# Single-core transformer blocks: transposes and value products spread between the products of a weight chunk

## The chip, the cores and the metric

One core of one Trainium2 chip. The metric is device time in microseconds (us) of one execution of the whole program; lower is better. The kernel is one launch with all weights read from HBM once (588 MB read in the profiled execution).

## What is computed

Two transformer blocks of depth 1 on 256 tokens of width 2048, all in float32, one after the other:

```python
# first block
xn = rms_norm(h, attn_norm_gain); proj = xn @ w_in            # 2048 x 6160
fox_o = forgetting_attention(fq, fk, fv, fg + forget_bias)    # 16 heads of 64
dil_o = dilated_attention(rope(dq), rope(dk), dv)             # 16 heads of 64
h = h + concat(rms_norm(fox_o), rms_norm(dil_o)) @ w_out
h = h + peer(rms_norm(h), ...)     # 16384 experts: gelu(x @ down) * gates, then @ up
h = rms_norm(h, final_norm_gain)
# second block
proj = rmsnorm(x) @ w_in_2                                    # 2048 x 5136
out_a = swa_sink_attention(...)    # 12 heads, window 128, learned sinks
out_b = gla_chunked(...)           # 4 heads of gated linear attention
out_c = stick_breaking_attention(...)   # 8 heads
x = x + concat(rmsnorm(out_a), rmsnorm(out_b) * silu(br), rmsnorm(out_c)) @ w_out_2
x = x + square(relu(rmsnorm(x) @ w_mlp_in_2)) @ w_mlp_out_2   # width 8192
out = rmsnorm(x, norm_final_2)
```

## The kernel before

The kernel is written engine by engine, with semaphores by hand. Its backbone on TensorE is a stream of weight chunks. A chunk is 256 rows of a weight matrix by up to 512 columns. For each chunk SyncE loads it (L402), ScalarE writes its high part (`split_hi`, L566), VectorE its low part (`split_lo`, L571), and TensorE issues twelve products: for each of two row halves `kk` and two token tiles `t`, high x high, high x low and low x high (L1610 to L1612 in `chunk`, L1761 to L1763 in `part`). A ring of four chunks (RING) lies between the engines, and the last product of a chunk raises `chunk_used`. Eight chunks (SUB) make a block of columns, accumulated in PSUM banks 0 to 3; banks 4 to 7 are left for the rest.

The rest of TensorE's work are short jobs, all written into the same instruction stream. Where a job stands is set by hand, in lists of chunk numbers; ScalarE and VectorE have their part of it in the same lists, LEAD = 4 chunks later, because they run ahead by the ring.

- `x_turn` (L1676) and `x_turn2` (L1935) transpose the activations, four 128 x 128 tiles for each pair of row tiles, for the next projection; ScalarE and VectorE copy them out into high and low parts (L624, L1046, L840, L1338). Places: XTURN_AT and XTURN2.
- For each pair of attention heads: `turn_pair` / `turn_swa` / `turn_sb` transpose Q and K (four tiles into bank 4), the scores follow one chunk later, `turn_pair_p` (L1731) transposes the probabilities (six tiles into banks 4 and 5) three chunks later, `pv_pair` / `pv_swa` / `pv_sb` multiply them with V (six products of 64 columns) five or eight chunks later. The dilated heads have six products more with a matrix of ones (2 columns) for the sums, L1747 to L1749. Places: PAIR_AT, SWA_AT, SB_AT.
- `turn_pq` (L1843) transposes the queries of the expert layer.
- `turn_back` (L1869) transposes hidden blocks of the expert layer, read back from HBM by GpSimd (L530), and `turn_hidden` (L1625) those of the last layer: eight tiles each.

Each of these functions first waits on its semaphores, then issues all its instructions, and the last one raises the semaphore of the job. It is called after the twelve products of a chunk. A transpose is `pe.transpose`: the tile is the stationary operand and the identity matrix is streamed. A product of two float32 operands appears as two instructions in the trace; a product of the weight stream or a transpose as one.

Of the kernel before, what the change touches and what calls it, by code (L numbers as in the profile page):

```python
# [26 lines left out]
P = 128  # L27
S = 256
NT = S // P
# [134 lines left out]
def build(nc, a, out):  # L164

    ctx = ExitStack()
    with ctx:
# [1430 lines left out]
        def _(pe):  # L1598
            mm = pe.matmul

            def chunk(B, parity, c, n, hi, lo):
                pe.wait_ge(lo_made, SUB * B + c + 1)
                for kk in range(2):
                    k = 2 * c + kk
                    wh = w_hi[:, c % RING, kk * n:kk * n + n]
                    wl = w_lo[:, c % RING, kk * n:kk * n + n]
                    for t in range(NT):
                        o = ps[:, bank(parity, t), 0:n]
                        xh, xl = hi[:, k, t * P:t * P + P], lo[:, k, t * P:t * P + P]
# [40 lines left out]
            def x_turn(j):  # L1650

                if j < 8:
                    pe.wait_ge(x_loaded[j // 2], 16)
                    src = h
                elif j < 16:
                    pe.wait_ge(head_out, (8, 10, 12, 14, 16)[max(j - 11, 0)])
                    src = mix
                else:
                    pe.wait_ge(added_out, 5 + (j - 16) // 2)
                    src = h  # L1660
# [12 lines left out]
                for kk in range(2):  # L1673
                    k = 2 * (j % 8) + kk
                    for t in range(NT):
                        last = pe.transpose(ps[:, XTURN_BANK[j], kk * S + t * P:kk * S + t * P + P], src[:, t, k * P:k * P + P], ident)  # L1676
                last.then_inc(x_turned, 1)
# [5 lines left out]
            def turn_pair(n, turns):  # L1683

                q, k, _ = pair_cols(n)
                if n < FOX_PAIRS:
                    pe.wait_ge(copied_out, drained(q, q + P - 1, k, k + P - 1))
                else:
                    pe.wait_ge(roped, 1 if n < 10 else 2 if n == 10 else 3)
                if n:  # L1690
                    pe.wait_ge(p_copied, n)
                pe.wait_ge(x_lo_made, turns)
                for m, at in enumerate((q, k)):
                    for t in range(NT):
                        last = pe.transpose(ps[:, 4, m * S + t * P:m * S + t * P + P], proj1[:, t, at:at + P], ident)
                last.then_inc(qk_turned, 1)
# [26 lines left out]
            def turn_pair_p(n, turns):  # L1723

                pe.wait_ge(exp_made, n + 1)
                pe.wait_ge(x_lo_made, turns)
                if n:
                    pe.wait_ge(head_out, n)
                for j in range(2):
                    for b in range(3):  # L1730
                        last = pe.transpose(ps[:, 4 + j, b * P:b * P + P], prob[:, j, b * P:b * P + P], ident)  # L1731
                last.then_inc(p_turned, 1)

            def pv_pair(n):

                pe.wait_ge(p_copied, n + 1)
                v = pair_cols(n)[2]
                pe.wait_ge(copied_out, drained(v, v + P - 1))
                for j in range(2):
                    o, pT = ps[:, 5, P * j:P * j + P], probT[:, j]  # L1740
                    v0, v1 = (proj1[:, t, v + HD * j:v + HD * j + HD] for t in range(NT))
                    mm(o[:, 0:HD], pT[:, 0:P], v0, start=True, stop=True)
                    mm(o[:, HD:2 * HD], pT[:, P:2 * P], v0, start=True, stop=False)
                    last = mm(o[:, HD:2 * HD], pT[:, 2 * P:3 * P], v1, start=False, stop=True)
                    if n >= FOX_PAIRS:
                        o, ones = ps[:, 5, S + 4 * j:S + 4 * j + 4], KC1(K_ONES, 2)
                        mm(o[:, 0:2], pT[:, 0:P], ones, start=True, stop=True)  # L1747
                        mm(o[:, 2:4], pT[:, P:2 * P], ones, start=True, stop=False)
                        last = mm(o[:, 2:4], pT[:, 2 * P:3 * P], ones, start=False, stop=True)  # L1749
                last.then_inc(pv_made, 1)  # L1750

            def part(s, name, b, c, parity, n, hi, lo, first, last_c):

                pe.wait_ge(lo_made, s + 1)
                for kk in range(2):
                    k = 2 * c + kk
                    wh, wl = w_hi[:, s % RING, kk * n:kk * n + n], w_lo[:, s % RING, kk * n:kk * n + n]
                    for t in range(NT):
                        o = ps[:, bank(parity, t), 0:n]
                        xh, xl = hi[:, k, t * P:t * P + P], lo[:, k, t * P:t * P + P]  # L1760
                        mm(o, xh, wh, start=(c == first and kk == 0), stop=False)  # L1761
                        mm(o, xh, wl, start=False, stop=False)  # L1762
                        last = mm(o, xl, wh, start=False, stop=(c == last_c and kk == 1))  # L1763
                last.then_inc(chunk_used, 1)
# [5 lines left out]
            x_turn(0)  # L1770
            x_turn(1)
            for s, (name, b, c) in enumerate(SEQ):
                if name == "in1":
# [5 lines left out]
                    part(s, name, b, c, i % 2, N1, x_hi, x_lo, 0, 7)  # L1779
                elif name == "out1":  # L1780
# [8 lines left out]
                    if c < 4:  # L1789
                        part(s, name, b, c, b % 2, WIDE, a_hi, a_lo, 0, 3)  # L1790
                    else:
                        part(s, name, b, c, b % 2, WIDE, x_hi, x_lo, 4, 7)
                else:
# [7 lines left out]
                    part(s, name, b, c, b % 2, WIDE, x_hi, x_lo, 0, 7)  # L1801
                turns = 2 + sum(at < s for at in XTURN_AT[2:])
# [16 lines left out]
                for n, at in enumerate(PAIR_AT):  # L1819
                    if s == at + 5:  # L1820
                        pv_pair(n)
                    if s == at:
                        turn_pair(n, turns)
                    if s == at + 1:
                        score_pair(n)
                    if s == at + 3:
                        turn_pair_p(n, turns)
                for j, at in enumerate(XTURN_AT):
                    if s == at:
                        x_turn(j)  # L1830
# [4 lines left out]
            def turn_pq(g):  # L1835

                pe.wait_ge(copied_out, c0 - 1 if g < 6 else c0)
# [354 lines left out]
```

## Time and profile before

| | |
|---|---|
| Median of 3 runs | 3116.03 us (3115.39 to 3116.09) |
| The profiled execution | 3111.83 us, its span 3110.0 us |
| TensorE products busy | 3073.7 us, 99% of the span |
| TensorE weight loads busy | 2609.2 us, 84% |
| VectorE, ScalarE, GpSimd busy | 1773.8, 1464.2, 638.3 us |
| Mean share of the DMA engines | 0.57 on the main queue |

Busy time of TensorE is modelled from pipelined products that overlap one another, so what an instruction costs is read from the distances between starts. The row PEld shows the weight load of each product. The trace is of one execution.

### The profile page before, as it was taken

What the parts mean: (1) busy time and instruction counts of PE and PEld (TensorE: products, weight loads), DVE (VectorE), ACT (ScalarE), POOL (GpSimd) and SP (SyncE); (2) the same over time, 40 slices, a digit from 0 to 9 for tenths busy, and PEclk for the clock granted to TensorE, in tenths of its full rate; (3) what the DMA queues carried; (4) which work ended last, traced back from release to release, by engine and by line L of the source; (5) the groups of instructions that cost most, each with busy time, mean ns of one, the idle gap of its engine ahead of it and who ended that gap; (6) DMA issues with size and microseconds to landing.
All of it is one profiled execution on the core that took longest, in us unless ns stands there. A gap on an engine that the chain in (4) does not pass through costs nothing. (4 is left out here: it accounts for less than half of the span.)

```text
span 3110.0 us, 40502 instructions
## 1 busy us (share of the span) xinstructions
PE 3073.7 (99%) x14724; PEld 2609.2 (84%) x14724; DVE 1773.8 (57%) x2339; ACT 1464.2 (47%) x1822; POOL 638.3 (21%) x455
## 2 busy tenths in 40 slices
PE   8999999999999999999999999999999999999998
PEld 7999888888888888888888888899888888888886
DVE  5445554689864444565565556645776454545444
ACT  5444454554544444444444444554565444444453
POOL 3110000088888887000000000000000000000000
PEclk9999999999999999999999999999999999999999
DMA  6764467688888778777776775654446666666664
GB/s 217 244 203 135 136 202 253 194 217 217 216 218 221 214 219 249 272 238 239 238 230 212 226 250 182 190 181 147 127 140 186 187 191 189 189 190 187 191 186 148
DMA packets 215975, 627.60 MB, mean 202 GB/s; under 512 B 58139, under 2 KB 58789, under 8 KB 215472
## 3 DMA queue, kind: packets, MB, share of 16 engines
q1 hardware_dynamic: 156544, 549.79, 56.8%
q0 software_dynamic: 54464, 59.30, 7.7%
q10 hardware_dynamic: 4848, 16.94, 1.4%
q8 instruction: 73, 1.20, 0.2%
q14 instruction: 46, 0.38, 0.0%
HBM read 587.78 MB, written 38.14 MB: 201 GB/s over the span
## 5 line engine op out<-in xcount | busy, mean ns | idle before, releaser
L571 DVE TENSOR_TENSOR w_lo<-raw,w_hi 128x1024 fp32r<-128x1024 f32 (+2 forms) x1072 | 1280.0, 1196 | 1167.5 <-ACT w_hi L566 1164.7
L566 ACT ACTIVATE w_hi<-raw 128x1024 fp32r<-128x1024 f32 (+2 forms) x1072 | 1106.6, 1034 | 1342.0 <-PE ps L1612 1034.0
L1610 PE MATMUL ps<-w_hi,a_hi 128*128 128x512 f32 x1536 | 601.4, 392 | 0.0
L1612 PE MATMUL ps<-w_hi,a_lo 128*128 128x512 f32 x1536 | 598.1, 389 | 0.0
L1611 PE MATMUL ps<-w_lo,a_hi 128*128 128x512 f32 x1536 | 597.8, 389 | 0.0
L1610 PE MATMUL ps<-w_hi,x_hi 128*128 128x512 f32 x1504 | 587.3, 390 | 0.0
L1612 PE MATMUL ps<-w_hi,x_lo 128*128 128x512 f32 x1504 | 585.4, 389 | 0.0
L1611 PE MATMUL ps<-w_lo,x_hi 128*128 128x512 f32 x1504 | 585.2, 389 | 0.0
L468 POOL DMA_INDIRECT gates<-srch x256 | 518.4, 2025 | 151.3 <-issue 77.5
L1761 PE MATMUL ps<-w_hi,x_hi 128*128 128x440 f32 (+2 forms) x1184 | 450.4, 380 | 2.4 <-DVE x_lo L1046 2.4
L1763 PE MATMUL ps<-w_hi,x_lo 128*128 128x440 f32 (+2 forms) x1184 | 438.1, 370 | 0.0
L1762 PE MATMUL ps<-w_lo,x_hi 128*128 128x440 f32 (+2 forms) x1184 | 437.9, 370 | 0.0
L1612 PEld LDWEIGHTS ps<-w_hi,a_lo 128*128 128x128 f32 x1536 | 288.3, 188 | 60.2
L1611 PEld LDWEIGHTS ps<-w_lo,a_hi 128*128 128x128 f32 x1536 | 288.5, 188 | 58.6
L1610 PEld LDWEIGHTS ps<-w_hi,a_hi 128*128 128x128 f32 x1536 | 288.4, 188 | 58.5
L1612 PEld LDWEIGHTS ps<-w_hi,x_lo 128*128 128x128 f32 x1504 | 282.3, 188 | 58.9
L1611 PEld LDWEIGHTS ps<-w_lo,x_hi 128*128 128x128 f32 x1504 | 282.4, 188 | 58.0
L1610 PEld LDWEIGHTS ps<-w_hi,x_hi 128*128 128x128 f32 x1504 | 282.4, 188 | 57.9
L1761 PEld LDWEIGHTS ps<-w_hi,x_hi 128*128 128x128 f32 x1184 | 223.8, 189 | 27.1 <-DVE x_lo L1046 3.1
L1763 PEld LDWEIGHTS ps<-w_hi,x_lo 128*128 128x128 f32 x1184 | 223.2, 189 | 22.2
L1762 PEld LDWEIGHTS ps<-w_lo,x_hi 128*128 128x128 f32 x1184 | 224.1, 189 | 20.3
L530 POOL DMA_DIRECT2D big<-hid_rows x32 | 17.7, 555 | 475.0 <-PE ps L1869 471.6
(336 smaller groups left out, 1714.3 us busy)
## 6 DMA issues: line engine op xcount, KB each, us to landing
raw<-in_peer_down SPq DMA_DIRECT2D x256, 512.0 KB
raw<-in_peer_up SPq DMA_DIRECT2D x256, 512.0 KB
raw<-in_w_mlp_in SPq DMA_DIRECT2D x128, 512.0 KB
raw<-in_w_mlp_out SPq DMA_DIRECT2D x128, 512.0 KB
raw<-in_w_in SPq DMA_DIRECT2D x112, 440.0 KB
raw<-in_w_in SPq DMA_DIRECT2D x96, 428.0 KB
raw<-in_w_out SPq DMA_DIRECT2D x64, 512.0 KB
gates<-zero POOLq DMA_DIRECT2D x32, 512.0 KB, 4.8
```

Source lines behind the costliest of these rows:

```text
L468: nc.gpsimd.indirect_dma_start(tables[t], bass.IndirectOffsetOnAxis(ap=slot_at[:, t, slot:slot + 1].bitcast(U32), axis=0), slot_gate[:, t, ...
L530: pool.dma_start(hid_ring[:, buf].rearrange("p t n -> p (t n)"), hid_rows[n]).then_inc(reloaded[buf], 16)
L566: act.activation(w_hi[:, c % RING, 0:2 * n], raw[:, c % RING, 0:2 * n], ACT.Copy).then_inc(hi_made, 1)
L571: nc.vector.tensor_tensor(w_lo[:, c % RING, 0:2 * n], raw[:, c % RING, 0:2 * n], w_hi[:, c % RING, 0:2 * n].bitcast(F32), ALU.subtract).th ...
L1610: mm(o, xh, wh, start=(k == 0), stop=False)
L1611: mm(o, xh, wl, start=False, stop=False)
L1612: last = mm(o, xl, wh, start=False, stop=(k == KT - 1))
L1761: mm(o, xh, wh, start=(c == first and kk == 0), stop=False)
L1762: mm(o, xh, wl, start=False, stop=False)
L1763: last = mm(o, xl, wh, start=False, stop=(c == last_c and kk == 1))
```

## The change

Each of the jobs named above becomes a function of a position `m` and issues one instruction (for a float32 product, one call) at each position. `chunk` and `part` take a function `between` and call it after each of their twelve products, with m = 0 to 11. A job waits on its semaphores at its position 0. So after the change a transpose or a short product stands behind one product of the weight stream and ahead of the next.

Jobs of attention pairs, `turn_pq` and `x_turn2` / `x_turn` move from behind chunk s into chunk s + 1, at positions 0 and up; `x_turn` with 8 <= j < 16 and `x_turn2` up to chunk 116 go to positions 6 to 9. The eight transposes of `turn_back` and of `turn_hidden` go to positions 4 to 11 of the chunk behind which they stood; the last turn of a round in `turn_hidden` goes to positions 4 to 11 of chunk 3 of block 4, from the start of chunk 4. `chunk_used` is raised by the twelfth product as before, ahead of what stands at position 11. The scores, the sums of the stick-breaking heads, the linear attention and the first eight activation transposes stay in groups. ScalarE, VectorE, GpSimd and SyncE are not changed.

```diff
-            def chunk(B, parity, c, n, hi, lo):
+            def chunk(B, parity, c, n, hi, lo, between=None):
 ...
                         xh, xl = hi[:, k, t * P:t * P + P], lo[:, k, t * P:t * P + P]
+                        m = 6 * kk + 3 * t
                         mm(o, xh, wh, start=(k == 0), stop=False)
+                        if between:
+                            between(m)
                         mm(o, xh, wl, start=False, stop=False)
+                        if between:
+                            between(m + 1)
                         last = mm(o, xl, wh, start=False, stop=(k == KT - 1))
-                last.then_inc(chunk_used, 1)
+                        if m == 9:
+                            last.then_inc(chunk_used, 1)
+                        if between:
+                            between(m + 2)
 ...
-                def turn_hidden(r, i):
-                    pe.wait_ge(copied_out, acts + 4 * r + i + 1)
-                    free = h0 + 4 * r + i - 1
-                    if not static(free) or free > 0:
-                        pe.wait_ge(hid_lo, free)
-                    for jj in range(4):
-                        for t in range(NT):
-                            last = pe.transpose(ps[:, 4 + 2 * (i % 2) + jj // 2, (jj % 2) * S + t * P:(jj % 2) * S + t * P + P],
-                                                hid[:, t, jj * P:jj * P + P], ident)
-                    last.then_inc(hid_turned, 1)
+                def turn_hidden(r, i, m):
+
+                    if m == 0:
+                        pe.wait_ge(copied_out, acts + 4 * r + i + 1)
+                        free = h0 + 4 * r + i - 1
+                        if not static(free) or free > 0:
+                            pe.wait_ge(hid_lo, free)
+                    if 0 <= m < 8:
+                        jj, t = divmod(m, NT)
+                        ins = pe.transpose(ps[:, 4 + 2 * (i % 2) + jj // 2, (jj % 2) * S + t * P:(jj % 2) * S + t * P + P],
+                                           hid[:, t, jj * P:jj * P + P], ident)
+                        if m == 7:
+                            ins.then_inc(hid_turned, 1)
 ...
-                                if c == 4:
-                                    turn_hidden(r, 3)
                                 pe.wait_ge(hid_lo, h0 + 4 * r + c // 2 + 1)
-                            chunk(b0 + 8 * r + i, i % 2, c, WIDE, x_hi if i < 4 else a_hi, x_lo if i < 4 else a_lo)
-                        if 1 <= i < 4:
-                            turn_hidden(r, i - 1)
+
+                            def between(m, i=i, c=c):
+                                if i in (1, 2, 3) and c == 7:
+                                    turn_hidden(r, i - 1, m - 4)
+                                if i == 4 and c == 3:
+                                    turn_hidden(r, 3, m - 4)
+                            chunk(b0 + 8 * r + i, i % 2, c, WIDE, x_hi if i < 4 else a_hi, x_lo if i < 4 else a_lo, between)
 ...
+            def pv_pair(n, m):
+
                 v = pair_cols(n)[2]
-                pe.wait_ge(copied_out, drained(v, v + P - 1))
 ...
+                if m == 0:
+                    pe.wait_ge(p_copied, n + 1)
+                    pe.wait_ge(copied_out, drained(v, v + P - 1))
+                if m < 6:
+                    j, b = divmod(m, 3)
+                    at = v + HD * j
+                    q0 = P * j + HD * min(b, 1)
+                    ins = mm(ps[:, 5, q0:q0 + HD], probT[:, j, P * b:P * b + P], proj1[:, b // 2, at:at + HD],
+                             start=(b < 2), stop=(b != 1))
+                    if m == 5 and n < FOX_PAIRS:
+                        ins.then_inc(pv_made, 1)
+                elif n >= FOX_PAIRS:
+                    j, b = divmod(m - 6, 3)
+                    q0 = S + 4 * j + 2 * min(b, 1)
+                    ins = mm(ps[:, 5, q0:q0 + 2], probT[:, j, P * b:P * b + P], KC1(K_ONES, 2), start=(b < 2), stop=(b != 1))
+                    if m == 11:
+                        ins.then_inc(pv_made, 1)
 ...
+            def beside1(s):
+
+                turns = 2 + sum(at < s - 1 for at in XTURN_AT[2:])
+
+                def between(m):
+                    for n, at in enumerate(PAIR_AT):
+                        if s - 1 == at + 5:
+                            pv_pair(n, m)
+                        if s - 1 == at:
+                            turn_pair(n, turns, m)
+                        if s - 1 == at + 3:
+                            turn_pair_p(n, turns, m)
+                    for j, at in enumerate(XTURN_AT):
+                        if s - 1 == at and j >= 8:
+                            x_turn(j, m if j >= 16 else m - 6)
+                return between
 ...
+                        def between(m, i=i, c=c):
+                            if i == 3 and fill_next and c % 2:
+                                turn_back(nu + 1 if up else nu, c // 2, m - 4)
+                            if beside:
+                                beside(SUB * i + c, m)
 ...
+            def beside2(s):
+
+                turns = 24 + sum(x[0] < s - 1 for x in XTURN2)
+
+                def between(m):
+                    for n, at in enumerate(SWA_AT):
+                        if s - 1 == at + 5:
+                            pv_swa(n, m)
+                        if s - 1 == at:
+                            turn_swa(n, turns, m)
+                        if s - 1 == at + 3:
+                            turn_pair_p(PAIRS + n, turns, m)
+                    for n, at in enumerate(SB_AT):
+                        if s - 1 == at + 8:
+                            pv_sb(n, m)
+                        if s - 1 == at:
+                            turn_sb(n, turns, m)
+                    x_turn2(s - 1, m if s > 116 else m - 6)
+                return between
```

## Rows read from the trace of the kernel before

**Rows 1.** The page: TensorE's busy time, and its granted clock in 40 slices.
```profile
PE 3073.7 (99%) x14724; PEld 2609.2 (84%) x14724; DVE 1773.8 (57%) x2339; ACT 1464.2 (47%) x1822; POOL 638.3 (21%) x455
...
PEclk9999999999999999999999999999999999999999
```

**Rows 2.** Groups by line and form, TensorE: xcount | busy us, mean ns | idle.
```profile
L1869 PE MATMUL ps<-fix,big 128*128 128x128 f32 x256 | 33.1, 272 | 0.0
...
L1731 PE MATMUL ps<-fix,big 128*128 128x128 f32 x132 | 18.8, 280 | 6.8 <-DVE big L1471 4.4 <-ACT hs L910 2.3
L1625 PE MATMUL ps<-fix,big 128*128 128x128 f32 x128 | 16.6, 272 | 0.0
L1743 PE MATMUL ps<-big 128*128 128x64 f32 x64 | 12.4, 275 | 0.0
...
L1748 PE MATMUL ps<-kc,big 128*128 128x2 f32 x32 | 5.8, 251 | 0.0
```

**Rows 3.** Timeline of TensorE, undisturbed stretch: start us, duration us, what.
```profile
2439.87 0.39 PE L1610 MATMUL ps<-w_hi,x_hi 128*128 128x512 f32 x1
...
2445.99 0.39 PE L1610 MATMUL ps<-w_hi,x_hi 128*128 128x512 f32 x1
```

**Rows 4.** Timeline of TensorE around a group of eight transposes.
```profile
2429.91 0.39 PE L1612 MATMUL ps<-w_hi,x_lo 128*128 128x512 f32 x1
2430.15 1.03 PE L1625 MATMUL ps<-fix,big 128*128 128x128 f32 x8
...
2431.71 0.39 PE L1610 MATMUL ps<-w_hi,x_hi 128*128 128x512 f32 x1
```

**Rows 5.** Timeline of the weight loads at the end of that group.
```profile
2430.91 0.19 PEld L1610 LDWEIGHTS ps<-w_hi,x_hi 128*128 128x128 f32 x1
2431.02 0.19 PEld L1611 LDWEIGHTS ps<-w_lo,x_hi 128*128 128x128 f32 x1
```

**Rows 6.** Timeline of TensorE around the twelve instructions of a value product.
```profile
126.27 0.36 PE L1763 MATMUL ps<-w_hi,x_lo 128*128 128x440 f32 x1
...
128.01 0.36 PE L1762 MATMUL ps<-w_lo,x_hi 128*128 128x440 f32 x1
```

**Rows 7.** Timeline of TensorE, sum products of a dilated pair.
```profile
279.57 0.36 PE L1748 MATMUL ps<-kc,big 128*128 128x2 f32 x2
279.79 0.36 PE L1749 MATMUL ps<-kc,big 128*128 128x2 f32 x2
```

**Rows 8.** Timeline of TensorE behind another group of eight, products 2 to 10.
```profile
2453.91 0.39 PE L1611 MATMUL ps<-w_lo,x_hi 128*128 128x512 f32 x1
...
2455.76 0.39 PE L1610 MATMUL ps<-w_hi,x_hi 128*128 128x512 f32 x1
```

**Rows 9.** Waits of TensorE: us in total, times, longest us.
```profile
PE ps L1731 <- DVE big L1471: 4.4, 1, 4.4
PE ps L2080 <- issue: 3.0, 1, 3.0
```

**Rows 10.** Timeline of all engines ahead of the first stick-breaking sum.
```profile
2260.32 0.60 PE L1935 MATMUL ps<-fix,big 128*128 128x128 f32 x4
...
2261.40 0.82 ACT L840 ACTIVATE x_hi<-ps,gT 128x256 fp32r<-128x256 f32 x2
...
2264.27 0.84 ACT L968 ACTIVATE big<-big 128x768 f32<-128x768 f32 x1
...
2270.79 0.87 DVE L1338 SCALAR_TENSOR_TENSOR x_lo<-ps,gT,x_hi 128x256 fp32r<-128x256 f32 x2
...
2271.76 0.77 PE L2080 MATMUL ps<-k_end,kc 128*128 128x128 f32 x2 [2.96 <-issue]
```

**Rows 11.** Timeline around a turn of P and its copy, all engines.
```profile
216.38 0.82 PE L1731 MATMUL ps<-fix,big 128*128 128x128 f32 x6
216.60 1.08 DVE L571 TENSOR_TENSOR w_lo<-raw,w_hi 128x880 fp32r<-128x880 f32 x1 [2.06 <-ACT w_hi L566]
...
217.59 0.95 DVE L1133 COPY big<-ps 128x768 f32<-128x768 f32 x1
```

More of the change, by code:

```diff
@@ L1681, in pair_cols, with turn_pair @@
                     DQ + P * (n - FOX_PAIRS), DK + P * (n - FOX_PAIRS), DV + P * (n - FOX_PAIRS))
-            def turn_pair(n, turns):
+            def turn_pair(n, turns, m):
                 q, k, _ = pair_cols(n)
[L1686 to L1696, printed above, removed]
+                if m == 0:
+                    if n < FOX_PAIRS:
+                        pe.wait_ge(copied_out, drained(q, q + P - 1, k, k + P - 1))
+                    else:
+                        pe.wait_ge(roped, 1 if n < 10 else 2 if n == 10 else 3)
+                    if n:
+                        pe.wait_ge(p_copied, n)
+                    pe.wait_ge(x_lo_made, turns)
+                if m < 4:
+                    at, t = (q, k)[m // NT], m % NT
+                    ins = pe.transpose(ps[:, 4, m * P:m * P + P], proj1[:, t, at:at + P], ident)
+                    if m == 3:
+                        ins.then_inc(qk_turned, 1)
             def score_pair(n):
@@ L1752, in part, with turn_pair_p @@
-            def part(s, name, b, c, parity, n, hi, lo, first, last_c):
+            def turn_pair_p(n, turns, m):
+                if m == 0:
+                    pe.wait_ge(exp_made, n + 1)
+                    pe.wait_ge(x_lo_made, turns)
+                    if n:
+                        pe.wait_ge(head_out, n)
+                if m < 6:
+                    j, b = divmod(m, 3)
+                    ins = pe.transpose(ps[:, 4 + j, b * P:b * P + P], prob[:, j, b * P:b * P + P], ident)
+                    if m == 5:
+                        ins.then_inc(p_turned, 1)
@@ L1754, in part @@
+            def part(s, name, b, c, parity, n, hi, lo, first, last_c, between):
                 pe.wait_ge(lo_made, s + 1)
@@ L1769, in _ @@
             pe.transpose(ps[:, 7, 0:48], grow, ident[0:48, 0:48]).then_inc(gT_turned, 1)
-            x_turn(0)
-            x_turn(1)
+            for j in range(2):
+                for m in range(4):
+                    x_turn(j, m)
+            def beside1(s):
[12 more added lines that the diff above has]
+                return between
             for s, (name, b, c) in enumerate(SEQ):
@@ L1778, in _ @@
                         pe.wait_ge(x_lo_made, c + 1)
[L1779 removed]
+                    part(s, name, b, c, i % 2, N1, x_hi, x_lo, 0, 7, beside1(s))
                 elif name == "out1":
@@ L1800, in _ @@
                         pe.wait_ge(x_lo_made, 16 + c + 1)
-                    part(s, name, b, c, b % 2, WIDE, x_hi, x_lo, 0, 7)
-                turns = 2 + sum(at < s for at in XTURN_AT[2:])
+                    part(s, name, b, c, b % 2, WIDE, x_hi, x_lo, 0, 7, beside1(s))
                 if s == 12:
@@ L1819, in _, with turn_pq @@
                 for n, at in enumerate(PAIR_AT):
[L1820 to L1823, printed above, removed]
                     if s == at + 1:
                         score_pair(n)
[L1826 to L1827 removed]
                 for j, at in enumerate(XTURN_AT):
[L1829 to L1830 removed]
+                    if s == at and j < 8:
+                        for m in range(4):
+                            x_turn(j, m)
             b0, c0, d0, _ = sections["peer"]
[L1835 to L1844 removed]
+            def turn_pq(g, m):
+                if m == 0:
+                    pe.wait_ge(copied_out, c0 - 1 if g < 6 else c0)
+                    if g >= 2:
+                        pe.wait_ge(pq_copied, g - 1)
+                if m < 4:
+                    at, t = 2 * g + m // NT, m % NT
+                    ins = pe.transpose(ps[:, 4 + g % 2, m * P:m * P + P], pq[:, t, at * P:at * P + P], ident)
+                    if m == 3:
+                        ins.then_inc(pq_turned, 1)
             def key_scores(n):
@@ L1931, in x_turn2 @@
-                    pe.wait_ge(x_lo_made, 24 + j - (1 if j >= 1 and XTURN2[j - 1][2] != bank_ else 0))
-                    for kk in range(2):
-                        k = 2 * g + kk
-                        for t in range(NT):
-                            last = pe.transpose(ps[:, bank_, kk * S + t * P:kk * S + t * P + P], src[:, t, k * P:k * P + P], ident)
-                    last.then_inc(x_turned, 1)
-            def open2(pos):
-                x_turn2(pos - 32)
-            phase(True, 8, 7, True, False, open2)
+                    if m == 0:
+                        x_turn2_waits(s, j, g, bank_)
@@ L1944, in gla, with open2 @@
+            def open2(pos, m):
+                x_turn2(pos - 33, m)
+            phase(True, 8, 7, True, False, beside=open2)
             def gla(pos):
```

261 lines of the change are left out of this document (118 added, 143 removed).

## Prediction
> **What bounds the kernel now.** I read the page first: TensorE is busy 99% of the span at full granted clock, so only its own time, or a wait of it, can move the end [rows 1]. Then the groups of instructions by line and form, for the counts of what is moved [rows 2]; then the timeline of TensorE and of its weight loads, because the busy column overlaps instructions and only distances between starts show what one costs; last the waits. Words: W is a product of the weight stream (440, 428 or 512 columns), T a transpose, V one instruction of a value product, S one of a sum product (an f32 product is two instructions each). A W of 512 starts every 0.2267 us in an undisturbed stretch: 6.12 us for 27 of them [rows 3].
>
> **How many are moved.** T: 256 + 132 + 128 by three rows [rows 2], and by the code 64 (`x_turn` from j = 8), 96 (`x_turn2`), 64 (`turn_pair`), 32 (`turn_pq`), 24 (`turn_swa`), 16 (`turn_sb`): 812. V: three lines of 64 as the one shown, plus 12 for each of 6 window and 4 stick-breaking pairs: 312. S: three lines of 32: 96. Of the T, 584 go behind W of 512 columns, 228 behind narrower ones. They stand in 144 groups. No instruction is removed or added; only neighbours change.
>
> **What one T costs in its group.** From the last W ahead of a group of eight to the fourth W behind it are 1.80 us [rows 4]. Four of these are W: 4 x 0.2267 = 0.907. The rest, 0.893, is 0.112 us for each T. The loads say why. The load for the W behind begins at 2430.91, when the last T begins, and 0.76 us after the first T: 0.76 / 7 = 0.109 from T to T. The next load begins 0.11 later, when that W really starts [rows 5]. So one load runs ahead, for the next instruction alone, and it begins when the product ahead of it begins.
>
> **What V and S cost.** From the last W of 440 columns (0.20 us) to the second one behind twelve V are 1.74 us: (1.74 - 0.40) / 12 = 0.112 each [rows 6]. S has only 2 columns to stream and still starts every 0.11 us: two take 0.22 [rows 7]. So S and V are held by the weight load of the next instruction, not by their columns.
>
> **What the change makes of it.** Let an instruction cost the longer of its own streaming and the load for the next.
> - V and S: behind a W their own load is hidden, but the load of the W behind them, or of their second half, starts only when they start, and takes the same 0.112. In the group each exposes its successor's load; interleaved it exposes the W's. Change: 0.
> - T: its neighbour behind is now a W (0.112, rounded up from the 0.11 of [rows 5], as V shows it) where it was mostly another T (0.109). 812 - 144 = 668 T x 0.003 = 2.0 us more.
> - W between T: behind a group the pitch isn't 0.2267 at once. In one place the next eight intervals take 1.85 us, 0.231 each [rows 8]. I can't name the cause; interleaved, each W of 512 has a T at its side and should stay so. 584 x 0.0046 = 2.7 us. The bounds are 0 (the disturbance belongs to the group's end) and 0.009 each (twice the mean, were each W disturbed from both its sides), 5.3 us. I take the mean since the stretch of [rows 8] is the nearest to the new order.
> - The same beside V: 5 pairs of 12 products and 4 of 6 behind W of 512, 84 x 0.0046 = 0.4 us, bounds 0 and 0.8.
>
> The Trainium skill speaks for a gain here ("TensorE: Matmul & The Clock Gate", section "Step-by-step: what each phase is for"): weight loads are pulled ahead of products in flight, so the next tile's weights load while this tile's product runs. Taken for every load, short products beside long ones would expose none, which is rival 2. The trace agrees with the pull-ahead itself, but for a single load, and then the load behind the short product stays in view.
>
> **Waits.** TensorE waits 4.4 us for one probability turn and 3.0 us ahead of a stick-breaking sum [rows 9]. The first comes from DVE being late, so it shrinks only by the one W (0.2 us) now issued ahead of the wait; a shorter wait of the same kind likewise: -0.4 us. The other: `x_turn2` entries 90 to 93 are moved to the second half of the following chunk, some 2 us later. ACT's copy at 2261.40 had its data since 2260.9 (turn at 2260.32, 0.60 long) and would start about 1.5 us later; behind it on ACT stand the exp and ln of the pair (the last from 2264.27), behind those DVE's logs, splits and the copy of 2270.79, after which the sum starts at 2271.76 [rows 10]. Nothing in this chain is idle long enough to absorb it: +1.5 us, bounds 0 and 1.6.
> Bank 4: TensorE turns P (0.82 us), DVE copies it (0.95 us), then the next pair's turn uses the bank [rows 11]. The turn of P now ends behind the sixth W of its chunk and the next turn begins behind the first W of the next: 7 W x 0.20 = 1.4 us, against 0.95 and about 0.2 of handing over. Cover 0.25 us, so 0. The hidden blocks' turns, 384 of the 812, still end behind the twelfth W of the same chunk (or eight W earlier, for the fourth block of a round), so ACT, DVE, POOL's reload of `hid_ring` and its DMA see no later time. `chunk_used` of such a chunk comes up to 7 x 0.112 = 0.8 us later than before, which delays ACT's split and SP's load for a ring of four chunks (over 10 us): 0. DVE waits longer for `pv_made` (up to a chunk and its V, about 5 us for a dilated pair) with `split_lo` of a chunk queued behind, which TensorE needs three chunks on: 0.
>
> Sum: 2.0 + 2.7 + 0.4 - 0.4 + 1.5 = 6.2 us. The profiled execution took 3111.8 us (span 3110.0 and 1.8 around it), so it becomes 3118.0. The median of the runs is 3116.0, 4.2 above it; the same step on it gives 3122.2, and I say 3122.
>
> **Rivals.**
> 1. My forecast, no cover gained and small losses, 3117 to 3126: the low end is 2.0 - 0.4 us and no more, the high end 2.0 + 5.3 + 0.8 + 1.6.
> 2. Loads are hidden on both sides: a short product beside a W costs its streaming alone. If T's 0.109 is streaming, T gains nothing to speak of, V with half the columns (64) streams half of that, 0.055, and gains 0.057, S gains all of its 0.11: 312 x 0.057 + 96 x 0.11 = 17.8 + 10.6 = 28 us, 3088. If T's 0.109 is a load too, its 128 columns would stream in 0.053 at 2.4 GHz (an estimate from the clock of [rows 1]), and 812 x 0.056 = 45 us more are gained: 3043. Against it: at 2430.91 the load waited for the last T, though the queue had it [rows 5].
> 3. A new wait, slower: the 0.25 us of cover at bank 4 isn't there, since DVE holds its copy of P behind a `split_lo` that waits for ACT, as at 217.59, where the copy starts only when the 1.08 us split ends [rows 11]. It decides when DVE starts the copy more than 0.25 us late. Thirteen pairs follow one another by four chunks; at 0.5 to 1 us each this is 6 to 13 us on top: 3128 to 3135. For it: all 16 + 6 pairs pass this place, and the slack halves (from 12 W to 7). Against it: the turn itself comes later too, when the split is over.
> 4. The change does nothing: if the disturbance of W is absent and the ACT chain has slack, what is left is 2 us, 3118. It is inside the first case.
>
> **Chances.** Forecast 0.72, rival 2 0.14, rival 3 0.14. A measurement of this kernel can tell about 0.2% from no change, 6.2 us, so the limits are 3109.8 and 3122.3. My forecast lies at the upper limit, and its low end is more solid than its high end (a mean pitch was taken for every W): 0.43 within, 0.29 above. Faster 0.14, same 0.43, slower 0.43. The range leaves out rival 2 and the far part of rival 3: 3112 to 3132. The likeliest case's own range is 3117 to 3126.
>
> **What would show it.** In the timeline of the changed kernel: the load of the W behind a T starts with that T and the W starts 0.11 later (right), or that load lies ahead of the T (rival 2). W, T, W, T takes 0.231 + 0.112 = 0.343 us a pair; 0.339 would mean no disturbance, under 0.335 a gain. A chunk of twelve W with eight T should take 12 x 0.2267 + 8 x 0.117 = 3.66 us. In the waits: new rows for the turn lines on DVE's copy of P decide rival 3; the wait ahead of the first stick-breaking sum should be 4.5 us. Wrong altogether: a chunk with eight turns under 3.57 us (T at its streaming alone, 0.107), or TensorE's waits beyond 35 us (now about 24).

## The result, and the profile after

| | before | after |
|---|---|---|
| Median on the same chip | 3115.23 us (3112.54 to 3116.09) | 3123.23 us (3122.88 to 3125.03) |
| Ratio, 95% interval | | 1.0029 (1.0018 to 1.0039) |
| The profiled execution | 3111.83 us, span 3110.0 | 3124.74 us, span 3122.9 |

The kernel is slower by 0.29%, some 9 us (5.6 to 12). The two profiled executions lie 12.9 us apart, more than the medians (8.0): the one of before was 3.4 us under its median here, the one of after 1.5 above. The forecast of 3122 us holds, its rivals don't. Part of this is luck: the sum has errors both ways that nearly cancel, which the traces show.

The page of after, TensorE's busy time and clock (beside [rows 1]):

```profile
PE 3081.4 (99%) x14724; PEld 2594.3 (83%) x14724; DVE 1780.2 (57%) x2339; ACT 1466.3 (47%) x1822; POOL 636.6 (20%) x455
...
PEclk9999999999999999999999999999999999999999
```

Same number of instructions, 7.7 us more of busy products. The timeline of TensorE in a chunk with eight transposes (beside [rows 3, 4]):

```profile
2440.26 0.39 PE L1614 MATMUL ps<-w_lo,x_hi 128*128 128x512 f32 x1
2440.49 0.27 PE L1635 MATMUL ps<-fix,big 128*128 128x128 f32 x1
2440.52 0.48 PE L1617 MATMUL ps<-w_hi,x_lo 128*128 128x512 f32 x1
2440.84 0.27 PE L1635 MATMUL ps<-fix,big 128*128 128x128 f32 x1
2440.86 0.48 PE L1611 MATMUL ps<-w_hi,x_hi 128*128 128x512 f32 x1
...
2442.56 0.27 PE L1635 MATMUL ps<-fix,big 128*128 128x128 f32 x1
```

And its weight loads (beside [rows 5]):

```profile
2440.49 0.19 PEld L1617 LDWEIGHTS ps<-w_hi,x_lo 128*128 128x128 f32 x1
2440.62 0.15 PEld L1635 LDWEIGHTS ps<-fix,big 128*128 128x128 f32 x1
2440.84 0.19 PEld L1611 LDWEIGHTS ps<-w_hi,x_hi 128*128 128x128 f32 x1
```

The load of a W starts with the transpose ahead of it (2440.49, 2440.84), not sooner. The W is drawn as starting 0.03 us behind the transpose, but with 0.48 us and not 0.39; the next transpose's load at 2440.62 tells when the W really began, since a load runs one instruction ahead and starts with the product in front of it. Read so, the W begins 0.13 us behind the transpose, where the prediction had 0.11. Six pairs of T and W take 2442.56 - 2440.49 = 2.07 us, 0.345 each; 0.343 was forecast, and a gain would have been under 0.335.

TensorE's waits, all that the view lists (beside [rows 9]):

```profile
PE ps L1798 <- DMA back<-in_ffn_norm_gain: 9.0, 1, 9.0
PE ps L2135 <- issue: 4.5, 1, 4.5
PE ps L1786 <- DVE x_lo L1046: 3.6, 3, 1.3
PE ps L1751 <- DVE big L1471: 3.4, 1, 3.4
PE ps L1751 <- ACT hs L910: 2.4, 1, 2.4
PE ps L1786 <- DVE x_lo L1338: 2.2, 1, 2.2
PE ps L2135 <- DVE k_end L1503: 2.0, 1, 2.0
PE ps L2012 <- DVE big L1363: 1.2, 1, 1.2
PE ps L1670 <- DVE big L1147: 0.4, 1, 0.4
PE ps L2068 <- DVE big L1480: 0.3, 1, 0.3
```

They add to 29.0 us (before: 23.5). The wait ahead of the first stick-breaking sum (L2135) is 4.5 us, as forecast. One row has no equal in before, the 2.0 us ahead of the second sum. The 2.2 us for `x_lo` of L1338 were 0.8 there, ahead of an x turn. The third wait for L1046 is in the first five chunks; it is also there in e3, e4 and e8 below, which have the code of before at that place. No line of a pair's turn of Q and K waits for the copy of P (L2068, such a line, waits 0.3 us for another instruction, and 0.5 in before): rival 3 is out.

Where the 12.9 us are, from the ends of the last product of each stretch:

| stretch | before | after | difference |
|---|---|---|---|
| first block, its two projections | 464.39 | 464.93 | +0.5 |
| expert layer and its queries | 1524.0 | 1526.8 | +2.8 |
| second block, chunks 0 to 94 | 280.4 | 280.2 | -0.2 |
| chunks 95, 98, 101 | 18.89 | 27.09 | +8.2 |
| the other chunks from 96 on, first MLP block | 120.8 | 121.4 | +0.6 |
| last layer, four rounds | 689.12 | 690.10 | +1.0 |

The first row is hardly the change's doing: the trace of after starts 1.8 us later (chunks 0 to 5), and that of before has 1.5 us at a lower clock in chunk 120 (below). In the second block, chunk 78 took 1.9 us less and chunk 83 took 1.7 more, which is told below.

Three chunks do two thirds of the harm. The reason is in the timeline of the sums of the first stick-breaking pair. Before, behind the first line of it in [rows 10]:

```profile
2272.32 0.63 PE L2081 MATMUL ps<-k_end,kc 128*128 128x128 f32 x2
...
2274.45 0.57 PE L2082 MATMUL ps<-k_end,kc 128*128 128x128 f32 x2
2274.86 0.39 PE L2083 MATMUL ps<-k_end,kc 128*128 128x128 f32 x2
```

After:

```profile
2276.38 0.77 PE L2135 MATMUL ps<-k_end,kc 128*128 128x128 f32 x2 [4.47 <-issue]
2276.94 0.64 PE L2136 MATMUL ps<-k_end,kc 128*128 128x128 f32 x2
...
2279.50 0.64 PE L2138 MATMUL ps<-k_end,kc 128*128 128x128 f32 x2
```

0.63 us for two against 0.39 is the lower clock. Before, the last of the eight sums is back at the full one; after, all eight and what follows run slow. The windows (us, busy of five engines, granted clock, DMA share, GB/s) of before:

```profile
2270.00:2274.00 4.00, 2.24 (x10) 2.27 (x11) 1.66 (x3) 1.06 (x3) 0.00 (x0) 0.68 0.78 241
2274.00:2278.00 4.00, 4.00 (x25) 3.87 (x24) 2.09 (x2) 0.31 (x1) 0.00 (x0) 0.90 0.05 22
```

and of after, behind the first wait and behind the second:

```profile
2274.00:2278.00 4.00, 1.62 (x7) 1.65 (x8) 2.28 (x4) 1.67 (x3) 0.00 (x0) 0.67 0.72 186
2278.00:2282.00 4.00, 4.00 (x16) 3.88 (x16) 1.83 (x2) 0.00 (x0) 0.00 (x0) 0.50 0.20 80
...
2302.00:2306.00 4.00, 1.98 (x11) 1.40 (x10) 3.12 (x4) 3.62 (x4) 0.00 (x0) 1.00 0.00 0
2306.00:2310.00 4.00, 4.00 (x20) 3.71 (x19) 2.88 (x4) 0.00 (x0) 0.00 (x0) 0.57 0.52 147
```

0.50 is the level of 1.2 GHz for a whole window. So a wait can be paid twice, as idle time and as slow products behind it: chunk 95 grew by 2.8 us, of which 1.5 are the wait; chunk 101 by 3.9, of which 2.0 are the wait.

Whether a short wait is paid twice differs from trace to trace. Ahead of the probability turn of chunk 83 TensorE waits 2.3 us in before and 2.4 in after. Before, the window behind has the full clock; in after it hasn't, and the chunk takes 7.22 us and not 5.48:

```profile
2234.00:2238.00 4.00, 4.00 (x16) 3.58 (x15) 3.06 (x4) 1.00 (x2) 0.00 (x0) 0.57 0.51 161
```

The clock also falls without a wait. In chunk 120 of the first block, behind value products and scores, it was low in the trace of before, and full in that of e3, which has the same code there (8.45 and 6.95 us for the chunk); first before, then e3:

```profile
384.00:388.00 4.00, 4.00 (x15) 2.72 (x14) 2.01 (x4) 0.78 (x3) 0.00 (x0) 0.59 0.01 4
```

```profile
384.00:388.00 4.00, 4.00 (x31) 3.18 (x31) 1.24 (x3) 0.00 (x0) 0.00 (x0) 1.00 0.37 123
```

So a difference of some 1.5 us between two traces can be of this kind, and there is one trace of each kernel.

Why the second sum is late shows in the timeline of ScalarE in after:

```profile
2297.62 0.84 ACT L840 ACTIVATE x_hi<-ps,gT 128x256 fp32r<-128x256 f32 x2 [3.76 <-PE ps L1964]
2298.48 1.28 ACT L967 ACT_TABLE_LOAD   x1
...
2301.93 0.85 ACT L968 ACTIVATE big<-big 128x768 f32<-128x768 f32 x1
```

ScalarE stands 3.76 us at the turn of entry 97, whose last transpose TensorE now issues behind product 10 of chunk 98; the pair's exp and ln are queued behind it. In before the same copy starts at 2287.78, 2.8 us behind the end of chunk 97 (2284.98); here it is 6.6 us (2290.99).

### The profile page after: what moved, and what is told of

It is laid out like the page before. It is cut to its first block and busy times, and to the rows that moved or that the text cites. A ratio compares the mean times of both kernels' runs of the same rounds, so it can differ in the third digit from the quotient of the medians.

```text
span 3122.9 us, 40502 instructions
## 1 busy us (share of the span) xinstructions
PE 3081.4 (99%) x14724; PEld 2594.3 (83%) x14724; DVE 1780.2 (57%) x2339; ACT 1466.3 (47%) x1822; POOL 636.6 (20%) x455
## 5 line engine op out<-in xcount | busy, mean ns | idle before, releaser
L1611 PE MATMUL ps<-w_hi,a_hi 128*128 128x512 f32 x1536 | 607.7, 396 | 0.0
L1617 PE MATMUL ps<-w_hi,a_lo 128*128 128x512 f32 x1536 | 607.5, 395 | 0.0
L1614 PE MATMUL ps<-w_lo,a_hi 128*128 128x512 f32 x1536 | 604.4, 393 | 0.0
L1786 PE MATMUL ps<-w_hi,x_hi 128*128 128x440 f32 (+2 forms) x1184 | 456.9, 386 | 5.8 <-DVE x_lo L1046 3.6
L1788 PE MATMUL ps<-w_lo,x_hi 128*128 128x440 f32 (+2 forms) x1184 | 455.2, 384 | 0.0
L1790 PE MATMUL ps<-w_hi,x_lo 128*128 128x440 f32 (+2 forms) x1184 | 450.8, 381 | 0.0
```

## The experiments

Each ran beside the kernel before on the same chip; ratios are to it. It was at 3113.53, 3113.8, 3114.55 and 3113.66 us in the four groups of runs (e1 to e4; e10; e7 to e9; e11 to e14). The interval of each ratio is about 0.001 to either side, so a difference of two of them is known to about 0.0014 (4 us); smaller ones are read from the traces. "Theory A" is that of the prediction, corrected by the trace of after: single turns cost little, and most of the loss is in the waits that the x turns at 90 to 118 bring.

**e1, the x turns back in groups.**

```
-                    x_turn2(s - 1, m if s > 116 else m - 6)
+                    if not 90 <= s - 1 <= 118:
+                        x_turn2(s - 1, m if s > 116 else m - 6)
...
+                if 90 <= s <= 118:
+                    for m in range(4):
+                        x_turn2(s, m)
```

> The changed kernel, but the eight activation turns between chunks 90 and 118 of the second block stand in groups behind their chunk again, as in the kernel before. Theory A (a few late turns are most of the loss: the product of chunk 98 and the stick-breaking sums wait for copies of these turns, and the idle time halves TensorE's clock for a while): chunks 94 to 102 of that stage take 34.9 us again where the changed kernel takes 43.3, about 7 to 9 us less in the whole, so about 3115 to 3117. Theory B (the loss is the product pitch beside a transpose, everywhere): under 1 us less.

3117.83 us, ratio 1.0011 (1.0002 to 1.0020). Eight turns, 32 of 812 transposes, give back 0.0018, some 5.6 us: less than the 7 to 9 expected, as the 2.4 us wait for `x_lo` stays: the chunks behind 94 up to 102 take 36.7 us, not the 34.9 of before (43.3 in after).

```profile
PE ps L2135 <- issue: 3.0, 1, 3.0
...
PE ps L1964 <- DVE x_lo L1338: 2.4, 1, 2.4
```

**e2, the hidden turns back in groups** (`turn_hidden` and `turn_back`, 384 transposes, called with m = 0 to 7 behind the chunk).

> The changed kernel, but the 48 groups of eight hidden-block turns are issued in groups again. Theory A: each group gives back 0.06 to 0.08 us, so 3 to 3.5 us less than the changed kernel, about 3120. Theory B (all of the loss lies here, the rest is scatter): 8 us less, about 3115. If a transpose were cheaper alone between products (rival 2 of the prediction), the time would rise.

3120.25 us, ratio 1.0020 (1.0011 to 1.0029). A round of the last layer is at 177.72 us again, and seven rounds of `up` at 634.48: half of the transposes give back 0.0009, some 2.8 us. By itself that is within the noise of two ratios; the stretches of the traces give 2.6 us in the expert layer and 1.0 in the last.

**e3, only the hidden turns spread**, on the kernel before (the change's own `chunk`, `turn_hidden` and `turn_back`).

> The kernel before, with only the 48 groups of eight hidden-block turns spread over positions 4 to 11 of their chunk. Theory A: 3 to 3.5 us more than the kernel before, about 3118.5, and a round of the last layer takes 177.97 us, not 177.72. Theory B: about 8 us more.

3117.85 us, ratio 1.0014 (1.0005 to 1.0023), waits as before. The traces give +1.06 us in the last round of `down`, +2.24 in seven rounds of `up`, -0.78 in the eighth and +0.25 in each round of the last layer: 3.5 us for 48 groups, 0.06 to 0.08 each.

**e4, only the x turns at 90 to 118 late**, on the kernel before.

> The kernel before, with only the eight activation turns between chunks 90 and 118 of the second block moved into the next chunk (positions 6 to 9), as the change does. Theory A: new waits of TensorE ahead of chunk 98 (2 us), and 1.5 us more ahead of the first sum and 2 us ahead of the second, with the lower clock behind them: 6 to 9 us more than the kernel before, about 3122. Theory B: under 1 us more.

3118.52 us, ratio 1.0016 (1.0007 to 1.0025). That is 5 us more than before, under the 6 to 9 expected. Both sums wait as in after:

```profile
PE ps L2088 <- issue: 4.5, 1, 4.5
...
PE ps L2088 <- DVE k_end L1503: 2.0, 1, 2.0
...
PE ps L1762 <- DVE x_lo L1338: 0.7, 1, 0.7
```

Chunk 95 takes 11.06 us (8.80 before), chunk 101 6.84 (4.57). But the wait for `x_lo`, expected at 2 us, is 0.7 (0.8 in before): that of 2.2 in after needs another part of the change. The code has one such part there, `pv_sb`, and e10, which keeps it and has these x turns in groups, waits 2.4 us at this place. Before, the first pair's value products (1.34 us) and the turn of entry 97 stood between chunks 97 and 98, and TensorE did them while VectorE finished the tile; now they lie among the products of chunk 98, behind the wait. Work that covered a wait was moved to its other side.

**e10, the rest**: the changed kernel with the edits of e1 and e2 both.

> The changed kernel with both the hidden turns and the turns at 90 to 118 of the second block back in groups: what is left is spreading the turns, value products and sum products of the attention pairs, the first block's x turns and the turns at 124 to 131. Theory A: few of these cost anything (in about 80 chunks four to twelve small ones, 0.004 us each, and a gain of some 0.4 us where transposes and value products share a chunk): 0 to 2 us above before, ratio 1.0000 to 1.0007. Rival (the cost is general, each of 1100 spread instructions costs about 0.01 us, and the two parts undone are not special): 4 us or more above before, ratio over 1.0012.

3114.04 us, ratio 0.9999 (0.9990 to 1.0008): the rest comes to nothing in sum, theory A. It isn't nothing in each place: chunk 78 takes 8.00 us and not 9.77, chunk 83 5.29 and not 5.48, chunk 98 7.19 and not 5.53 (the covering work that moved). Part of this zero may be chance: in e1, in e13 and in after chunk 83 takes 7.2 us, at a lowered clock behind a wait that is hardly longer (2.4 or 2.5 us against 2.1).

**e13, the x turns behind the first four products**, on the changed kernel.

```
-                    x_turn2(s - 1, m if s > 116 else m - 6)
+                    x_turn2(s - 1, m)
```

> The changed kernel with the x turns at 90 to 118 of the second block behind the first four products of the next chunk and not behind the seventh to tenth. Theory A (the cost lies in the waits that the lateness brings): these turns come 1.3 us earlier, the wait before the first sum falls from 4.5 to about 3.2 us, the wait for the turned tile at chunk 98 from 2.2 to about 1.0, the second sum's 2.0 to under 1; 3 to 5 us less than the changed kernel, ratio to before 1.0013 to 1.0020. Rival (the cost lies in the spreading of these turns, wherever in the chunk): as the changed kernel, 1.0029.

3118.07 us, ratio 1.0013 (1.0004 to 1.0022). The instructions are spread as in the change, only six products sooner, and 0.0016 (5 us) come back: it is their lateness. The first sum waits 3.3 us, the second for nothing over 0.25. What I had wrong is chunk 98, whose wait stays at 2.3 us, as the covering work is still behind it; and the chunk took 8.49 us at a lowered clock, where e14 (below) has the same wait, the full clock and 6.91:

```profile
2290.00:2294.00 4.00, 3.05 (x18) 2.73 (x18) 0.90 (x3) 0.72 (x2) 0.00 (x0) 0.83 0.37 131
2294.00:2298.00 4.00, 4.00 (x17) 3.41 (x16) 2.59 (x7) 3.95 (x5) 0.00 (x0) 0.75 0.00 0
```

**e11, hidden turns two at a time.** On e3. The edit reached the 16 groups of `turn_hidden` and not the 32 of `turn_back`, so only a round of the last layer can be compared; what was expected of the whole kernel doesn't apply.

```
...
+                    if 0 <= m < 8 and m % 2 == 0:
+                        turn_hidden(r, i, m)
+                        turn_hidden(r, i, m + 1)
```

> The kernel before with its hidden turns spread over a chunk, but two at a time behind every second product: four products of a group are followed by transposes and not eight. A profiled round of the last layer took 177.72 us with groups of eight and 177.97 with single ones. Theory A (what is paid is the disturbance of each product that stands alone between transposes, its load and its own start, 0.008 us each): half of it, a round takes 177.84 to 177.86 us, the whole kernel 1.8 us above before, ratio 1.0004 to 1.0010. Rival (it is paid once for each group, or with each transpose that is moved): 177.72 or 177.97.

3117.81 us, ratio 1.0013 (1.0004 to 1.0022). The first pair of transposes of a round and of the next round, in the timeline of TensorE:

```profile
2434.93 0.38 PE L1635 MATMUL ps<-fix,big 128*128 128x128 f32 x2
...
2612.84 0.38 PE L1635 MATMUL ps<-fix,big 128*128 128x128 f32 x2
```

A round takes 177.91 to 177.92 us, neither 177.85 nor one of the ends. Half as many interruptions keep 0.20 of the 0.25 us. Products up to eight behind the group still start 0.001 to 0.009 us late. So the disturbance isn't a fixed sum for each W beside a T; what makes it stays open.

**e7, value products alternating with transposes**, on the kernel before, at 11 places of the first block. There the value products of pair n stand with the turn of pair n + 1, mostly a chunk sooner.

```
+                while turns_ or beside:
+                    if beside:
+                        beside.pop(0)()
+                    if turns_:
+                        last = pe.transpose(*turns_.pop(0), ident)
```

> The kernel before; only in the first block, where the next pair's q and k are turned four or five chunks behind a pair (11 places), the pair's value products are issued at that chunk's end too, alternating value product, transpose, value product, transpose; nothing else is spread. Theory A (a product costs the longer of its own streaming and the load of the next weights): a value product streams 0.054 us and costs 0.112 for the load behind it, a transpose loads in 0.055 and streams 0.107, so in alternation the transpose's short load lies under the value product and the value product's long load under the transpose: four times 0.05 = 0.2 us less per place, 2.3 us in all, ratio 0.9993 (0.9990 to 0.9997). Rival (the value products now wait for the copy of P, a chunk earlier than before): up to 1 us more per place, ratio 1.002 and a wait at the value products in the profile.

3111.69 us, ratio 0.9991 (0.9982 to 1.0000). Timeline of TensorE in e7 (a value product is two instructions):

```profile
207.52 0.28 PE L1700 MATMUL ps<-fix,big 128*128 128x128 f32 x1
207.63 0.33 PE L1758 MATMUL ps<-big 128*128 128x64 f32 x2
207.80 0.28 PE L1700 MATMUL ps<-fix,big 128*128 128x128 f32 x1
207.92 0.33 PE L1758 MATMUL ps<-big 128*128 128x64 f32 x2
208.09 0.28 PE L1700 MATMUL ps<-fix,big 128*128 128x128 f32 x1
```

A transpose and a value product take 0.285 us, against 0.109 + 2 x 0.112 = 0.333 in groups: theory A. The ratio alone wouldn't tell it from no change. The two chunks of a place together fell by 0.06 to 0.14 us (5.90 + 2.85 to 4.62 + 3.99 at the first), about 1.1 us in all, half of the 2.3 expected: behind a V the W takes 0.254 us by the ends in the timeline, where behind a T it took its usual 0.200. The rest of the median's 2.9 us isn't explained by them; it is within the interval. What is open: the eleven times of e7 lie within 0.9 us (3111.18 to 3112.00), the 26 of before beside it between 3111.88 and 3116.24. Stretches at a lower clock as that of chunk 120, which the trace of e7 hasn't got, would make such a difference; one trace of each doesn't show it. No new wait came up.

**e8, the waits of the second block moved**, on the kernel before.

```
-          ... (90, 0, 4), (91, 1, 5), (92, 3, 4), (93, 4, 5), (96, 5, 4), (97, 2, 4),
+          ... (91, 3, 4), (92, 4, 5), (96, 5, 4), (97, 2, 4), (102, 0, 4), (104, 1, 4),
...
+                    if pos in (47 + 3 * t, 48 + 3 * t):
+                        half = proj2[:, t, BQ + 384 * (pos - 47 - 3 * t):BQ + 384 * (pos - 46 - 3 * t)]
+                        step(V.reciprocal(half, half))
```

> The kernel before with its longest waits of TensorE in the second block taken away: the turns of two tiles that are first used at 108 and 109 go from 90 and 91 to 102 and 104 (the others to 91, 92), so that the first sum of the stick-breaking attention isn't issued behind four x turns; and VectorE's two reciprocals of 768 columns (5 us each) are split in halves over two positions each. Theory A (these waits, 3.0 and 4.4 us and some small ones, are paid in full, and the idle time lowers the clock behind it): 5 to 9 us less than before, ratio 0.9970 to 0.9985, the wait at the first sum under 1.5 us. Rival (behind each wait the next chain is late by the same amount, so that it only moves): ratio 0.9995 to 1.0005 with new waits of the same sum.

3108.18 us, ratio 0.9983 (0.9974 to 0.9992), 5.3 us less than before by the ratio (6.4 by the medians): theory A.

```profile
PE ps L1732 <- DVE big L1472: 2.0, 1, 2.0
PE ps L2081 <- issue: 1.5, 1, 1.5
```

Chunk 95 takes 5.83 us (8.80), chunk 78 6.77 (9.77). Only half of the 2.97 us of chunk 95 is the wait; the other half is the clock, now full in the window of the sums:

```profile
2266.00:2270.00 4.00, 2.87 (x22) 2.87 (x23) 2.97 (x5) 1.65 (x3) 0.00 (x0) 1.00 0.59 176
```

1.1 us come back in chunks 103, 105 and 107, where the two turns now stand.

**e9, e7 and e8 together.**

> The kernel before with both: value products alternating with transposes in the first block, and the two waits of the second block moved. If the parts add: the sum of the two runs, theory A 7 to 11 us less than before, ratio 0.9963 to 0.9978, faster than both kernels. Rival: no faster than the better of the two.

3106.92 us, ratio 0.9975 (0.9966 to 0.9985), 7.8 us less than before and by the ratios 17 less than the changed kernel: faster than both kernels. The parts nearly add (2.8 + 5.3 us by the ratios), though its chunk 83 takes 7.19 us, at a lowered clock, where e8 had the same wait of 2.4 us, the full clock and 5.64.

**e12 and e14, the waits moved on the changed kernel**, e14 with the edit of e13 as well.

> The changed kernel with the edits of the run that moved the two waits: the turns of the tiles used at 108 and 109 at 102 and 104, the reciprocals split in halves. Theory A: the first sum now waits for nothing over 2 us, what stays of the change are the 3.5 us of the hidden turns, the 2.2 us wait at chunk 98 and little else, so about 5 us above the same edits without the change (ratio 0.9983 there): 0.9990 to 1.0005. Rival (the turns spread in the second block cost as much wherever they stand): 1.0010 or more.

> Both edits on the changed kernel: the two waits moved, and the x turns at 91 to 118 behind the first four products of the next chunk. Theory A: the wait at chunk 98 falls to about 1 us as well, so 1 to 2 us less than with the waits moved alone, ratio to before 0.9985 to 1.0000; what is left above the same edits without the change is the cost of the hidden turns, 3.5 us. Rival: no difference to the run with the waits moved alone.

e12 took 3121.04 us, ratio 1.0023 (1.0014 to 1.0032); e14 3114.94, ratio 1.0003 (0.9994 to 1.0012). e12 is a miss, with the time that its rival named: the first sum waits 3.0 us, not under 2, and the second 2.0 as in after. Taking two turns away shortens the queue ahead of the sum, but the turns left are still late. That it is their place and not their spreading shows in e14.

```profile
PE ps L1752 <- ACT hs L910: 4.0, 1, 4.0
...
PE ps L2136 <- issue: 3.0, 1, 3.0
PE ps L1787 <- DVE x_lo L1338: 2.2, 1, 2.2
PE ps L2136 <- DVE k_end L1504: 2.0, 1, 2.0
```

The 3.7 us won in chunk 78 came back in part in chunk 83 (7.22 to 8.83 us), before another probability turn. e14 takes 6 us off e12, not the 1 to 2 expected, and not in chunk 98, whose wait is 2.3 us: chunk 95 went from 8.90 to 6.20, chunk 101 from 8.49 to 5.02, and the clock is 1.00 in every window of 4 us from 2262 to 2314. Still 0.0020 above e8, some 6 us: the hidden turns' 3.5, 1.4 in chunk 98, 3.2 in chunk 83 and 0.4 each in 95 and 101, less 2.6 in chunk 78.

## Why the forecast held, and which steps failed

- **One load runs ahead, starting with the product in front of it; V and S gain nothing beside a W.** Right, by the loads of after and the 0.345 us of a pair. The other side of the rule, which I didn't use, is that neighbours do matter between short ones: a transpose's short load fits under a value product and its streaming covers the value product's load (e7). In after this happens by chance where short products and a turn share the places of a chunk: chunks 95 and 107 of the first block took 0.39 us less each. Some 0.22 of this is only the last sum product, which now stands behind the twelfth product and counts for the chunk after.
- **T: 668 x 0.003 = 2.0 us.** By the ends in the rows of after (start and duration added, and the profile models the ends) T ends at 2440.76, the W behind it at 2441.00 and the next T at 2441.11: T costs 0.11 us there, 0.109 to 0.110 over the whole group, as inside a group of before, and the term is 0. By the starts of the loads (2440.49, 2440.62, 2440.84) it costs 0.13 us and the W 0.22. Only the 0.345 us of the pair are certain, so which of this term and the next is mis-sized isn't shown.
- **W beside T: 584 x 0.0046 = 2.7 us.** By the same ends the W between transposes takes 0.235 us (0.24 in the rows), 0.008 over its pitch and not 0.0046, near the upper bound of 0.009. The two terms together are near in a group of eight: forecast 7 x 0.003 + 8 x 0.0046 = 0.058 us, measured 0.0625 in the last layer (177.97 against 177.72 us a round) and 0.08 in `up`. Outside the 48 groups, where the sum had half of its T and a third of its W, almost nothing was paid in sum (e10).
- **Probability turns: -0.4 us.** The two waits in question went from 4.4 and 2.3 to 3.4 and 2.4, so one shrank by 1.0 us and the other not at all. Chunks 78 and 83 together took 0.13 us less (-1.86 and +1.73): the sum is near by luck. Of the 1.86 us 1.0 is the wait and most of the rest the clock behind it; of the 1.73 us 0.2 is the wait and most of the rest the clock, which stayed full there in before.
- **First sum: +1.5 us, bounds 0 and 1.6.** The wait is exact (3.0 to 4.5), the term is the step that failed. It took a wait for its idle time alone, and only one consequence of late x turns. The runs put in its place: 1.5 us of wait and 0.8 to 1.3 at the lower clock in chunk 95 (e4, after); 2.0 us of wait ahead of the second sum, and in after 1.9 more at the lower clock, since entry 97 holds up the exp and ln of the second pair; 1.5 us in chunk 98, because `pv_sb` no longer covers the tile's way through ScalarE and VectorE. Together 8.2 us, far outside the bounds. Against that the terms for the rest were too high (e10: nothing in sum), and gains like the 2.0 us of e10 in chunks 78 and 83 weren't foreseen.
- **Bank 4: 0.** Right, no such wait in any run.

The total was within reach by luck, because the sum erred both ways: 6.2 us forecast, 9 measured (5.6 to 12).

## What to carry to other kernels

Spreading short instructions between long ones hides nothing when each load can run only one instruction ahead: pair short products by whose load fits under whose streaming instead. When work is moved later, look at what is queued behind it on the other engines, and at what it was covering where it stood; price each wait twice, with the products behind it at full and at half clock, since both occurred here. Eight of the 144 groups made over half of the loss, and moving a few waits by hand (e8) gave 5 us where spreading everything lost 9.

## What the runs showed of the hardware

- The clock followed waits of a few us. Chunk 95's sums ran at 1.00 behind waits of 1.5 (e8) and 1.8 us (e14), at 0.68 and 0.90 behind 3.0 (before), and at 0.67 and 0.50 behind 4.5 (after). But in e13 a wait of 2.3 us was followed by 0.83 and 0.75, in e14 one of the same length by 1.00; and the 2.0 us ahead of the second sum made chunk 101 longer by 3.9 us in after and by 2.3 in e4. The length of a wait alone doesn't tell it: behind 2.4 us at chunk 83 the window had 0.57 in after and 1.00 in e8. And without any wait the clock was 0.59 in before over chunk 120 of the first block, and 0.57 in e11 over chunk 91, where other traces of the same code had 1.00.
- A transpose of 128 columns costs 0.109 us in a group. That this is its streaming and not a load is worked out from e7: of the 0.285 us of a transpose and a value product, 0.109 and 0.112 leave 0.064 for the half of the value product under which the transpose's load lies. That load is also drawn shorter (0.15 us in the loads' timeline, against 0.19 for a W). Two kernels with transposes of half the columns (e5, e6), which would part the two directly, gave no time.
- Interrupted streams start some W 0.001 to 0.009 us late, up to eight products behind the interruption (e11). No run gave the cause.
- The same code took 347.5 us in the trace of before and 349.3 to 351.1 in others up to the end of the first projection (e3 and e4: +1.8, e8: +2.0, e11: +3.7). Some 1.8 us arise in the first five chunks; 1.6 of e11's are the low clock of chunk 91. Single profiled executions of this kernel can't be compared to better than that, and only stretches with equal starts can.
